# Joining the S5 input products of four states, and quartering the HGRN2 level products

**Profile.** The page is one execution under the profiler, slowest core; times in us unless marked ns, Lnnn a source line. Parts: engine busy times, 40 slices in busy tenths (PEclk is TensorE's granted clock), DMA queues, the critical chain, the costliest instruction groups (busy, mean ns, idle before and its releaser), DMA issues.

```text
span 1431.1 us, 26844 instructions
## 1 busy us (share of the span) xinstructions
PE 1410.6 (99%) x9370; PEld 1291.7 (90%) x9370; DVE 1047.6 (73%) x1405; ACT 763.5 (53%) x1060; POOL 157.0 (11%) x196
## 2 busy tenths in 40 slices
PE   8979999999999999999999999999999999999999
PEld 7869998999999999988888888888888888888887
DVE  7897885689978767767688777777777776445443
ACT  7474668853534454445565555555555554344342
POOL 1430000000000003322211111111111110000000
PEclk9999999999999999999999999999999999999999
DMA  7644454445554656666565656566665665666663
GB/s 272 189 147 150 148 183 128 160 160 165 174 180 151 190 169 235 200 191 188 176 199 187 197 184 193 185 193 188 191 190 183 195 185 179 206 195 196 199 201 109
DMA packets 74635, 261.58 MB, mean 183 GB/s; under 512 B 8593, under 2 KB 9137, under 8 KB 74449
## 3 DMA queue, kind: packets, MB, share of 16 engines
q1 hardware_dynamic: 73440, 256.41, 57.0%
q0 software_dynamic: 992, 4.37, 1.0%
q10 hardware_dynamic: 144, 0.01, 0.0%
HBM read 258.66 MB, written 2.10 MB: 182 GB/s over the span
## 4 chain that ended last, share of the span: by engine, by line
PE 85%; DVE 7%; issue 3%; DMA 2%; ACT 2%; POOL 1%; SPq 0%; POOLq 0%; DVEq 0%; ACTq 0%
PE bank L330 39%; PE bank L344 22%; PE bank L332 21%; DVE w_lo L952 3%; PE pair L376 3%; POOL merged L1509 1%; DMA raw<-w_in 1%; ACT w_hi L649 1%; DMA raw<-w_br 1%; DVE a_in L1125 1%; POOL merged L1511 1%; DMA x_first<-xT 0%; DVE x_first L1121 0%; DVE proj L960 0%; DVE tmp L967 0%
## 5 line engine op out<-in xcount | busy, mean ns | idle before, releaser
L952 DVE TENSOR_TENSOR w_lo<-raw,w_hi 128x1024 fp32r<-128x1024 f32 (+1 forms) x499 | 592.0, 1197 | 313.3 <-ACT w_hi L649 308.8
L649 ACT ACTIVATE w_hi<-raw 128x1024 fp32r<-128x1024 f32 (+1 forms) x499 | 511.0, 1030 | 424.3 <-PE bank L332 211.7
L330 PE MATMUL bank<-h,w_hi 128*128 128x512 f32 x1408 | 488.4, 390 | 0.0
L332 PE MATMUL bank<-h,w_lo 128*128 128x256 f32 x1408 | 397.1, 282 | 0.0
L344 PE MATMUL bank<-a_in,w_hi 128*128 128x256 f32 x2048 | 365.5, 282 | 1.4 <-DVE w_lo L952 1.4
L344 PEld LDWEIGHTS bank<-a_in,w_hi 128*128 128x128 f32 x2048 | 313.3, 189 | 7.0 <-issue 7.0
L330 PEld LDWEIGHTS bank<-h,w_hi 128*128 128x128 f32 x1408 | 264.4, 188 | 55.4
L344 PE MATMUL bank<-a_in,w_lo 128*128 128x256 f32 x1024 | 286.4, 280 | 0.0
L332 PEld LDWEIGHTS bank<-h,w_lo 128*128 128x128 f32 x1408 | 266.1, 189 | 0.0
L330 PE MATMUL bank<-act,w_hi 128*128 128x512 f32 x704 | 244.1, 390 | 0.0
L332 PE MATMUL bank<-act,w_lo 128*128 128x256 f32 x704 | 198.5, 282 | 0.0
(11 more groups left out here) (195 smaller groups left out, 1313.2 us busy)
## 6 DMA issues: line engine op xcount, KB each, us to landing
raw<-w_up SPq DMA_DIRECT2D x176, 512.0 KB, 3.7
raw<-w_in SPq DMA_DIRECT2D x159, 512.0 KB, 4.2
raw<-w_down SPq DMA_DIRECT2D x80, 512.0 KB, 4.3
raw<-w_out SPq DMA_DIRECT2D x32, 512.0 KB, 3.7
raw<-w_br SPq DMA_DIRECT2D x16, 512.0 KB, 3.6
raw<-w_br SPq DMA_DIRECT2D x16, 256.0 KB, 3.3
raw<-w_down SPq DMA_DIRECT2D x16, 256.0 KB, 2.7
raw<-w_glu SPq DMA_DIRECT2D x4, 512.0 KB, 3.3
```

Source lines behind the costliest of these rows:

```text
L330: pe.matmul(bank[b][:, :], w[:, k * P:(k + 1) * P], a.rearrange("p a t -> p (a t)"), start=first and n == 0, stop=False, skip_group_check= ...
L332: mm = pe.matmul(bank[b][:, 0:SEQ], l[:, k * P:(k + 1) * P], a[:, 0, :], start=False, stop=last and n == len(blocks) - 1, skip_group_check ...
L649: act_e.activation(w_hi[s][:, 0:blocks * P], raw[s][:, 0:blocks * P], ACT.Copy).then_inc(hi_ready, 1)
L952: ve.tensor_tensor(w_lo[s][:, w], raw[s][:, w], w_hi[s][:, w].bitcast(F32), ALU.subtract).then_inc(lo_ready, 1)
```

**Timings so far.**

| | us |
|---|---|
| Time, median of 3 runs | 1432.14 (1432.08 to 1433.0) |
| The profiled execution's own time | 1432.83 |
| Its span in the profile | 1431.1 |
| TensorE busy (PE), 9370 matmul records | 1410.6 |
| Weight loads busy (PEld) | 1291.7 |
| VectorE busy (DVE) | 1047.6 |
| ScalarE busy (ACT) | 763.5 |
| GpSimd busy (POOL) | 157.0 |

**Reference program.**

```python
h = rms_norm(x, norm_mix_g)
hq, hf, hi, hg, su, sq, sk, sv, gates = jnp.split(h @ w_in, split_at, axis=-1)
# HGRN2: gated linear recurrence, 4 heads of 128; scores with decay, causal
scores = jnp.einsum('bhtd,bhsd,bhtsd->bhts', qb, kb, decay)
o = scores @ vb + jnp.einsum('bhtd,bhde->bhte', qb * jnp.exp(b), S)
...
# S5: 32 groups of 16 channels, 64 complex states each
bu_re = jnp.einsum('gnc,blgc->blgn', bb_re, ug)
bu_im = jnp.einsum('gnc,blgc->blgn', bb_im, ug)
_, _, xs_re, xs_im = lax.associative_scan(combine, (a_sc_re, a_sc_im, bu_re, bu_im), axis=1)
y = einsum('gcn,blgn->blgc', c_re, xs_re) - einsum('gcn,blgn->blgc', c_im, xs_im) + d_skip * u
# stick-breaking attention, then
merged = sum over branches of sigmoid(gate) * (branch @ w_branch)
x = x + merged @ w_out
x = x + (silu(up[..., :D_FF]) * up[..., D_FF:]) @ w_down    # up: conv of rms_norm(x) @ w_up
```

**Modification.** Three things change. The S5 input products of two neighbouring pairs of states, bu(2c) and bu(2c+1), are issued at one place, round by round over the four groups of 32 rows, into both pair banks; the reads of VectorE keep their old places (STATES_AT). The HGRN2 levels 0 to 6 compute only the two diagonal 64x64 blocks of each 128x128 block, on the two halves of the partitions, into a block of their own (NEAR) at half width; level 7 computes the one 64x64 block between them. ScalarE copies NEAR into T2[6], and GpSimd zeroes its lower left block. In VectorE's order, the S5 tables of a step come after the states and outputs of that step (the bodies of the moved blocks are the same, apart from STATES_AT in place of AT).

```diff
@@ -90,8 +91,9 @@
 AT = {"norm1": 7, "s5_bT": 18, "hg_vT": 15, "hg_o": 30, "hg_ss": 31, "q_ss": 35, "k_ss": 35, "sb_vT": 36,
       "z0": 39, "z1": 39, "within0": 42, "within1": 42, "sb_o": 45}
 AT.update({f"lev{k}": 12 + 2 * k for k in range(LEVELS + 1)})
-AT.update({f"bu{k}": t for k, t in enumerate((43, 46, 50, 54, 58, 62, 66, 70))})
-AT.update({f"s5_y{c}": AT[f"bu{2 * c + 1}"] + 3 for c in range(4)})
+STATES_AT = (43, 46, 50, 54, 58, 62, 66, 70)
+AT.update({f"bu{k}": STATES_AT[k - k % 2] for k in range(8)})
+AT.update({f"s5_y{c}": STATES_AT[2 * c + 1] + 3 for c in range(4)})
 KINDS = (["norm1", "s5_bT"] + [f"lev{k}" for k in range(LEVELS + 1)] + ["hg_vT", "hg_o", "hg_ss", "q_ss", "k_ss", "sb_vT"]
          + ["z0", "within0", "z1", "within1", "sb_o"] + [f"bu{k}" for k in range(8)] + [f"s5_y{c}" for c in range(4)])
 PRODUCTS = sorted(KINDS, key=lambda name: (AT[name], KINDS.index(name))) + ["norm2"]
@@ -132,7 +134,8 @@
         eye = sb("eye", [P, P])
         upper = sb("upper", [P, P])
         lower = sb("lower", [P, P])
-        level_mask = sb("level_mask", [P, LEVELS, P], U8)
+        level_mask = sb("level_mask", [P, LEVELS, HALF], U8)
+        eye_half = sb("eye_half", [P, HALF])
         gain_mix = sb("gain_mix", [P, KT])
         gain_ffn = sb("gain_ffn", [P, KT])
         gain_hg = sb("gain_hg", [P, HEADS])
@@ -387,14 +390,21 @@
                 if k == 0:
                     pe.wait_ge(S("hg_k"), 1)
                     group_ready(pe, HG_Q)
-                    ops = [((0, P, (4 * b + h) * P, (4 * b + h + 1) * P), T4[2][:, h, b * P:(b + 1) * P],
-                            group(HG_Q)[:, h, b * P:(b + 1) * P], True, True) for b in range(2) for h in range(HEADS)]
+                    ops = [((j * HALF, (j + 1) * HALF, (4 * b + h) * HALF, (4 * b + h + 1) * HALF),
+                            T4[2][:, h, (2 * b + j) * HALF:(2 * b + j + 1) * HALF],
+                            group(HG_Q)[:, h, (2 * b + j) * HALF:(2 * b + j + 1) * HALF], True, True)
+                           for b in range(2) for h in range(HEADS) for j in range(2)]
                 else:
                     pe.wait_ge(S("hg_factors"), 2 * k)
                     W = T4[4 + k % 2]
-                    if k < LEVELS:
-                        ops = [((0, P, (4 * b + h) * P, (4 * b + h + 1) * P), W[:, h, b * P:(b + 1) * P],
-                                W[:, h, b * P:(b + 1) * P], True, True) for b in range(2) for h in range(HEADS)]
+                    if k < LEVELS - 1:
+                        ops = [((j * HALF, (j + 1) * HALF, (4 * b + h) * HALF, (4 * b + h + 1) * HALF),
+                                W[:, h, (2 * b + j) * HALF:(2 * b + j + 1) * HALF],
+                                W[:, h, (2 * b + j) * HALF:(2 * b + j + 1) * HALF], True, True)
+                               for b in range(2) for h in range(HEADS) for j in range(2)]
+                    elif k < LEVELS:
+                        ops = [((0, HALF, (4 * b + h) * HALF, (4 * b + h + 1) * HALF), W[:, h, 2 * b * HALF:(2 * b + 1) * HALF],
+                                W[:, h, (2 * b + 1) * HALF:(2 * b + 2) * HALF], True, True) for b in range(2) for h in range(HEADS)]
                     else:
                         ops = [((0, P, h * P, (h + 1) * P), W[:, h, 0:P], W[:, h, P:SEQ], True, True) for h in range(HEADS)]
                 fp32_product(f"lev{k}", ops)
@@ -417,6 +427,8 @@
 
                     for name in ("hg_vT", "lev7", "lev8"):
                         wait_taken(pe, name)
+                    pe.wait_ge(S("hg_within"), 2)
+                    pe.wait_ge(S("hg_zero"), 1)
                     v = group(HG_F).rearrange("p c (b t) -> p (c b) t", b=2)
                     ops = []
                     for h in range(HEADS):
@@ -469,20 +481,21 @@
                         ops += [((0, P, h * SEQ, (h + 1) * SEQ), v[:, h, :], w[:, at + i * SEQ:at + (i + 1) * SEQ], True, False),
                                 ((0, P, h * SEQ + P, (h + 1) * SEQ), v[:, 4 + h, :], w[:, at + 512 + i * P:at + 512 + (i + 1) * P], False, True)]
                     fp32_product("sb_o", ops)
-                for k in range(8):
-                    if n == AT[f"bu{k}"]:
-
-                        if k == 0:
+                for c in range(CT):
+                    if n == AT[f"bu{2 * c}"]:
+
+                        if c == 0:
                             wait_taken(pe, "s5_bT")
                             group_ready(pe, S5_U)
-                        ops = []
-                        for i in range(2):
-                            for r in range(2):
-                                s = 2 * k + i
-                                rows = slice(32 * (s % 4), 32 * (s % 4) + 32)
-                                ops.append(((0, P, (2 * i + r) * SEQ, (2 * i + r + 1) * SEQ), s5_bT[rows, r, s // 4, :],
-                                            group(S5_U)[rows, s // 4, :], True, True))
-                        fp32_product(f"bu{k}", ops)
+                        outs_ = [start_product(f"bu{2 * c + e}") for e in range(2)]
+                        for r in range(2):
+                            for i in range(4):
+                                rows = slice(32 * i, 32 * i + 32)
+                                at = (2 * (i % 2) + r) * SEQ
+                                mm = pe.matmul(outs_[i // 2][:, at:at + SEQ], s5_bT[rows, r, c, :], group(S5_U)[rows, c, :],
+                                               start=True, stop=True, skip_group_check=True)
+                                if r and i % 2:
+                                    mm.then_inc(product_done, 1)
                 for c in range(CT):
                     if n == AT[f"s5_y{c}"]:
 
@@ -609,6 +622,7 @@
 
 
         HG_FF, HG_QQ, HG_II, HG_GG, UU, SQ, SK = (group(g) for g in (HG_F, HG_Q, HG_I, HG_G, S5_U, SB_Q, SB_K))
+        NEAR = T[0][:, 512:1024].rearrange("p (s t) -> p s t", t=HALF)
         Z = tmp[:, 0:2, :].rearrange("p a b -> p (a b)")[:, 0:1536]
         LOG1P = tmp[:, 2:4, :].rearrange("p a b -> p (a b)")[:, 0:1536]
         SOFTP = tmp[:, 4:6, :].rearrange("p a b -> p (a b)")[:, 0:1536]
@@ -716,6 +730,12 @@
                         W = halves(T4[4 + k % 2], 2 ** (k - 1))
                         act_e.activation(W[1], halves(T4[1], 2 ** (k - 1))[1], ACT.Exp).then_inc(S("hg_decay"), 1)
                         act_e.activation(W[0], halves(T4[3], 2 ** (k - 1))[0], ACT.Exp).then_inc(S("hg_decay"), 1)
+                if n == AT["lev6"] + 2:
+                    wait_taken(act_e, "lev6")
+                    act_e.wait_ge(S("hg_levels"), LEVELS - 1)
+                    for j in range(2):
+                        rows = slice(j * HALF, (j + 1) * HALF)
+                        act_e.activation(T2[6][rows, :, j * HALF:(j + 1) * HALF], NEAR[rows, :, :], ACT.Copy).then_inc(S("hg_within"), 1)
                 if n == AT["hg_vT"] + 1:
                     wait_product(act_e, "hg_vT")
                     taken(act_e.activation(flat(HG_FF), product("hg_vT")[:, :], ACT.Copy), "hg_vT")
@@ -1064,19 +1084,24 @@
 
             def masks(step):
 
-                ve.wait_ge(S("iota"), 3)
-                diff, xor = T[4][:, 0:P].bitcast(I32), T[4][:, P:2 * P].bitcast(I32)
-                row = T[4][:, 2 * P:3 * P].bitcast(I32)
+                ve.wait_ge(S("iota"), 4)
+                diff, xor = T[4][:, 0:P].bitcast(I32), T[4][:, P:P + HALF].bitcast(I32)
+                place, row = T[4][:, 2 * P:2 * P + HALF].bitcast(I32), T[4][:, 3 * P:3 * P + HALF].bitcast(I32)
+                upper_half = T[4][:, 4 * P:4 * P + HALF]
                 if step == 0:
                     ts("masks", eye[:, :], diff, 0.0, None, ALU.is_equal)
                     return
                 if step == 1:
+                    ts("masks", row, row, float(HALF), float(HALF), ALU.is_ge, ALU.mult)
+                    tt("masks", row, place, row, ALU.subtract)
+                    tt("masks", upper_half, xor, row, ALU.is_gt)
+                    tt("masks", eye_half[:, :], xor, row, ALU.is_equal)
                     link(ve, ve.tensor_tensor(xor, xor, row, ALU.bitwise_xor), "masks")
                     ts("masks", upper[:, :], diff, 0.0, None, ALU.is_gt)
                     ts("masks", lower[:, :], diff, 0.0, None, ALU.is_lt)
-                for k in range(1, 4) if step == 1 else range(4, LEVELS):
-
-                    stt("masks", level_mask[:, k, :], xor, float(2 ** (k - 1)), upper[:, :], ALU.is_ge, ALU.mult)
+                for k in range(1, 4) if step == 1 else range(4, LEVELS - 1):
+
+                    stt("masks", level_mask[:, k, :], xor, float(2 ** (k - 1)), upper_half, ALU.is_ge, ALU.mult)
 
             def mixers(n):
                 if n == 1:
@@ -1141,19 +1166,25 @@
                             shape = [P, 1024 // (2 * h), h]
                             tt("hg_segments", suf[0], suf[0], bc(pre[1][:, :, h - 1:h], shape), ALU.add)
                             tt("hg_segments", pre[1], pre[1], bc(pre[0][:, :, h - 1:h], shape), ALU.add)
```

(72 more changed lines are left out.)

**Predicted.** TensorE, busy nearly throughout 90 to 500 us, was taken as the bound. Levels 3.9 us and S5 input products 2.7 us sum to 6.6 us, about three quarters let through: 5 us, so 1427 us, range 1421.5 to 1431.5.

**Effect.** New time over old: 0.9939, so faster.

The kernel after takes 1423.31 us (1422.65 to 1424.74, 4 runs) against 1432.11 us (1431.66 to 1433.0, 4 runs): 8.8 us less, a ratio of 0.9939 with a 95% interval of 0.9922 to 0.9956. The two profiled executions lie 10.2 us apart (spans 1431.1 and 1420.9 us), a little more than the medians.

What follows compares the result with a forecast made beforehand.

Steps and rivals of the forecast that it cites:

- 3.9 us in the levels: HGRN2 levels: quartered products at 1.35 us for levels 0 to 6 and 1.0 for level 7, from 1.79 each; 3.9 us saved.
- three quarters: Share of the 6.6 us of TensorE time saved that was let through to the kernel's end: 5 us.
- level 7: HGRN2's level 7, with half the matmuls, was taken at 1.0 us, against 1.79 us for each level before.
- S5 term: S5 input products: eight cost 9.1 us; four joint products at 1.6 us each were to save 2.7 us.
- the other case: S5 input products: if four row groups overlap like four column groups, a joint product takes about 1.1 us, four 4.4.
- strongest way to slower: S5 joint products wait for VectorE to read the preceding output: 2 us at three places, no level gain, 1436 us; slower 0.06.

**Why the prediction was right, and where it was not.**

The prediction said 1427 us, within 1421.5 to 1431.5, faster with a chance of 0.74; the kernel took 1423.3 us, 8.8 us less than before where 5 were forecast. It reasoned that TensorE is busy nearly all the time where the change acts, so that work taken off it mostly shortens the kernel: 3.9 us in the levels and 2.7 us in the S5 input products, of which three quarters should arrive. The direction and this mechanism held, and the time lies inside the range, but the sum was put together from terms that are partly wrong, and one gain it did not see at all.

**The main cause: the HGRN2 levels, as two column groups at work together.** With the new levels alone the kernel took 1426.2 us against 1432.5, 6.3 of the 8.8 us; the joint S5 products alone brought 1.9 us, and the new order of the tables alone 0.9 us, which is not separated from nothing. The three add up to 9.1 us. The 6.3 us are not all the levels' own: a memset that comes with them is worth about 1.4 (below). What the column groups are worth shows in the whole change with both 64x64 products sent to one of them: 1428.1 us against 1433.0, so 3.8 of the 8.8 us were gone.

**The slot of a level was sized nearly right, and it is the column groups that make it.** A slot is what a small product adds to the distance between the large matmuls around it. The prediction took 1.35 us for a level that cost 1.79; the slot went from 1.78 to 1.28 us. With both 64x64 products in one column group it was 2.21 us. So smaller blocks alone are slower than the full block, and two groups at a time are what saves. The Trainium skill, page "TensorEngine Tiling (Array Packing)", section "Key Properties", says that tiles operate independently and can execute weight loads and matmuls in parallel. The start distances agree: one record every 0.06 us in one group, two in the same time in two groups. The same section of the Trainium skill says that a change of tiling mode drains TensorE. The trace fits that: a level of 64-wide blocks starts 0.21 us after the last large matmul, one of full blocks 0.11 us after it.

**Levels 7 and 8 came out worse than priced.** The prediction gave level 7, with half the matmuls, 1.0 us. But its blocks all go to one column group, so its sixteen records take the 1.15 us of the other levels' thirty-two; with a short wait its slot is 1.45 us. Level 8, which the change leaves alone, went from a slot of 0.90 to 1.42 us. It now starts 0.53 us after the last large matmul instead of 0.13. Where the levels are slow, in one column group, and TensorE comes later, its slot is 0.93 us.

**At levels 0 and 1 a wait and the clock decide.** Between the starts of levels 0 and 1 only 0.4 us were saved, though level 0's product went from 2.05 to 1.15 us: TensorE waits for VectorE there (4.8 us before, 4.4 after), and VectorE's merge shrank by 0.5 us (1.21 to 0.68 us). Behind this wait level 1 runs with the granted clock mostly at the 1.2 GHz level, and how long the clock stays there differs from profile to profile. From 100 to 112 us, in steps of 4 us, it was 1.00, 0.62 and 0.96 of full speed before and 0.68, 0.50 and 0.97 after; so from level 1 to the transposes behind it nothing was saved (9.1 and 9.2 us), though level 1's product shrank from 3.5 to 2.0 us. In a variant of the kernel after, with the same levels and only the S5 products issued in another order, it was 0.81, 0.77 and 1.00, as little low in all as before, and that way took 8.3 us. From level 0 to HGRN2's output product it is 126.2 us before and 123.3 after, 2.9 us less, but 122.3 in the variant, 3.9 us less. Three other profiles with the old levels, in which the clock was low as long as in the kernel after, have 126.5 to 126.7 us, 3.2 to 3.4 us more than it. So at equal clock the levels are worth more than the 2.9 us of the ledger, and that the prediction's 3.9 us with three quarters let through also makes 2.9 is chance.

**The S5 term was mis-sized, from a misread row.** The prediction read eight records in 1.14 us as a rate of 0.11 us a record, took 1.6 us for a joint product and 2.7 us saved in all. It did name the other case, that four row groups overlap and a joint product takes about 1.1 us, and this is the one that came. The joint product of four states has the same slot as that of two, 1.27 us, so 4 x 1.27 = 5.1 us went away. The 0.11 us were an average of two records that start together every 0.21 us; with four row groups four start together, whether they are issued round by round or group by group (1.29 us and 1424.2 us with the latter). So the length of such a product follows the records of one row group and not how many groups take part; this is read from the start distances, since the trace does not name the row group of a record.

**More of the S5 term was lost on the way than a quarter.** With the joint products alone TensorE's waits in the S5 stretch rose from 1.8 to 5.1 us, and 1.9 of the 5.1 us of work taken off reached the end. VectorE's states and table steps set the pace there. One of these waits is the mechanism that the prediction named as its strongest way to slower, a joint product that waits for VectorE to read the preceding output; it had priced it at 2 us in three places. It cost 1.4 us in one place with the tables first. The larger part, 3.7 us of output products that wait for VectorE's rotated states (1.8 us before), it had not named. In the kernel after, TensorE's waits from 320 to 515 us are these:

```profile
PE pair L379 <- DVE proj L980: 1.7, 4, 0.5
PE bank L347 <- DVE w_lo L972: 0.8, 1, 0.8
PE pair L495 <- DVE proj L1269: 0.5, 1, 0.5
```

With the tables behind the states the second joint product waits 0.5 us, and the first output product 0.5 instead of 1.8 (2.5 with the joint products alone). The prediction did not price this reordering, the third part of the change, at all. It pays together with the joint products: from the first input product to the last output product it is 187.0 us with the levels alone, 186.6 with the tables alone, 185.2 with the joint products alone and 183.4 with all three, in profiles that have no low clock there. So 3.5 of the 5.1 us arrive, where the joint products alone bring 1.7 and the tables alone 0.4.

**A gain that nobody meant.** 1.4 us of the profiles' difference lie before the first level product. GpSimd's new memset of 0.5 us pushes its batch of ten loads from just ahead of a weight piece to just behind it, and the next weight piece, which ScalarE took at 52.85 us, is there at 51.3 us. The same memset put into the kernel before, and nothing else, moved level 0 from 85.44 to 83.94 us, and the median by 1.4 us, with an interval that includes no difference. The prediction had looked for the change's effects only where products were issued.

**What stays open.** The levels alone brought 6.3 us; the trace shows 3.2 in the levels and 1.6 ahead of them. The rest, about 1.5 us, is in these profiles the low clock behind the first S5 output product. The kernel before runs there at 0.59 of full clock for 4 us (window, its length, TensorE's busy time and records, clock, share and rate of the DMA):

```profile
344.00:348.00 4.00, 4.00 (x23) 0.59 0.13 18
```

The kernel with the levels alone does not, after the same wait of 1.8 us, and neither does the kernel after, so about 1.5 us of the 4.9 us that the two profiles differ by in the S5 stretch are this clock. The runs of the kernel before differ by as much among themselves: where the mean granted clock was 0.999 they took 1430.8 to 1431.7 us, where it was 0.994 1434.4 to 1435.8 us. So stretches of low clock come and go in one and the same kernel; whether the levels make this one rarer is not shown. Open as well is 1.0 us in the branch stage, which the change does not touch: from the first branch product that reads S5's output to the output projection it is 71.6 us before, 70.6 after, and 71.2 to 71.7 with the parts tried alone. In the four profiles with the old levels TensorE waits there once for 0.3 to 0.5 us, in the four with the new ones it does not; why is not known.

**What to carry to other kernels.**

Here a product of small tiles lasted as long as the records of one row or column group, so idle groups were filled at no cost; before dividing such a time by its number of records, see how many start together. Cutting a full block into smaller ones paid only where the pieces went to groups that work at the same time, and each level of small tiles lost about 0.3 us of its shorter records at the changes from and to full ones. When an engine is relieved by 5 us, look at once at the engine that feeds it: here VectorE gave 3.3 of them back as waits until its own order was changed too. And before a gain of a microsecond is put down to an edit, see whether the clock was low equally long in both profiles.

**What was not expected of the hardware.**

- Matmuls of four row groups of 32 rows were as quick group by group (slot 1.29 us) as round by round (1.27 us): the order of issue did not matter.
- Sixteen records of 64-wide blocks in one column group took 1.15 us, and so did thirty-two in two column groups.
- Half a microsecond of memset ahead of a batch of loads on GpSimd's queue let a 512 KB weight load on another queue be used at 50.8 instead of 52.85 us; in the kernel before the batch's first load, of 256 KB, was issued 0.1 us ahead of a weight piece, with the memset 0.5 us behind it.
- The granted clock after a wait is not the same from profile to profile: after 1.8 us of waiting at the same product it fell to 0.59 of full speed over 4 us in one profile and not at all in another, and with the joint products alone it stayed at full speed after a wait of 2.5 us.
